# Moving two steps of the expert loop of a decoder layer to other engines, and one step earlier

## The chip, the cores and the metric

The kernel runs on one core of a Trainium2 chip. That core has five engines with instruction queues of their own: TensorE (PE), VectorE (DVE), ScalarE (ACT), GpSimd (POOL) and SyncE (SP, which here only issues DMAs). Each queue runs in order; the engines meet only through semaphores. The metric is the time of one execution on the device, in microseconds. Three executions of the kernel before took 1654.82, 1658.34 and 1659.83 us; the median is 1658.34 us.

## The reference, cut to what matters

The layer computes an indexed sparse attention branch and a retention branch, merges them, and then sends each of 1024 tokens (width 1024) to two experts out of 16 (four groups of four). The change touches only the expert part:

```
g_sel = argmax(t @ w_group + b_group)                       # one group for each token
top_v, top_i = top_k(expert logits of that group, 2)        # two experts in it
comb  = one_hot(expert_id) * softmax(top_v) * g_w
hg = einsum('td,edf->tef', t, w_gate)                       # D = 1024 -> FF = 256
hu = einsum('td,edf->tef', t, w_up)
act = silu(hg) * hu * comb
out = einsum('tef,efd->td', act, w_down)                    # 256 -> 1024
```

Everything is float32. The kernel gets that precision out of TensorE by splitting each operand into a rounded part and a rest: `hi` is the operand cast to `fp32r` (the form that TensorE multiplies at full rate), and `lo` is the operand minus `hi`. A product is then three matmuls: hi by hi, hi by lo, lo by hi.

## The kernel before, in words

The program is one block for each engine, written out by hand; the order of each queue is the order of the Python code. Before the expert loop come the projections, attention, retention, the merge and the router. The router sorts the 2048 (token, expert) pairs by expert into 31 tiles of 128 rows (`NTILE = 31`), so that each tile has one expert. `tile_at` deals the tiles to the loop's steps: even steps take tiles 0 to 15, odd steps the tiles from 16 on.

One step `i` of the loop computes one tile. Its weights are 3 MB (gate and up, 1 MB each, and down, 1 MB), held in `e_raw[i % 2]` as three parts of 128x2048: parts `j = 0` and `j = 1` are each half of the gate and up weights, part `j = 2` is the down weights. SP loads them (`load_expert`, lines 602 to 620). It skips the transfer where a tile has the same expert as the tile before it in that buffer (`fresh`), so part of the steps load nothing. A part can be loaded when its `lo` of two steps earlier has been made (`elo_done[j]`), and SP waits for the three parts in the order 0, 1, 2, then goes on to the next tile.

The stages of a tile, by engine:

- POOL gathers its 128 rows of activations (`gather_rows`, line 1821), four steps ahead, and stores the finished rows (`store_y`, line 1813).
- PE transposes the rows (`turn_rows`, line 898), multiplies gate and up (`gate_up`, 24 matmuls of 512 columns), transposes the activated rows (`turn_act`, line 920), and multiplies down (`down`, 12 matmuls). In the loop, `work(i)` on PE is `turn_act(i-1)`, `turn_rows(i+1)`, `gate_up(i)`, `down(i-1)`. The three matmuls of a product are issued at lines 643 to 645.
- ACT makes each `hi`: of the weights (`w_part`, line 1253, 128x2048), of the rows (`x_part`, line 1259), of the activated rows (`a_part`, line 1275); it computes the Silu (line 1289) and copies the finished tile from PSUM to `e_y` (`rows_out`, line 1264).
- DVE makes each `lo`: of the weights (`w_part`, line 1626), of the rows (`x_part`, line 1630), of the activated rows (`a_part2`, line 1635), and multiplies Silu by up (line 1653, `arow`).

`turn_act(i)` waits for `arow` of step `i` (`gu_read`), `down(i)` for `at_lo`, for `elo_done[2]` and for the copy of the tile before (`ey_read`). `gate_up(i)` waits for part 0 at its start and for part 1 in its middle. On ACT the casts of parts 0 and 1 of the next tile stand ahead of the Silu of this one:

```
x_part(i + 1)
w_part(i + 1, 0)
w_part(i + 1, 1)
act.wait_ge(gu_full, i.n + 1)
A(gated[:], ps[:, B_GU:B_GU + FF], ACT.Silu).then_inc(gu_silu, 1)
w_part(i, 2)
```

After the loop the tiles are gathered back to token order, added to the residual and stored.

Of the kernel before, what the change touches and what calls it, by code (L numbers as in the profile page):

```python
# [26 lines left out]
ALU = mybir.AluOpType  # L27
ACT = mybir.ActivationFunctionType
F32 = mybir.dt.float32
# [7 lines left out]
D = 1024  # L37
# [7 lines left out]
NG, EPG, NE, FF = 4, 4, 16, 256  # L45
# [31 lines left out]
NTILE = S * 2 // P + NE - 1  # L77
# [111 lines left out]
def each_step(work, last):  # L189

    for i in range(last + 1):
        work(Step(i))


def program(nc, w, scratch, out):
    ctx = ExitStack()
    with ctx:
        def sem(name):
            return ctx.enter_context(nc.semaphore(name))
# [5 lines left out]
        def sb(name, shape, dt=F32, at=None):  # L205
            n = 4 * int(np.prod(shape[1:]))
            off = place[0] if at is None else at
            if at is None:
                place[0] += (n + 31) // 32 * 32
            assert off + n <= nc.sbuf_usable_end, (name, off + n, nc.sbuf_usable_end)  # L210
            return nc.alloc_sbuf_tensor_at(name, shape, dt, offset=off)
# [27 lines left out]
        ps = ctx.enter_context(nc.psum_tensor("ps", [P, 8 * BANK], F32))  # L239
# [72 lines left out]
        e_raw = [sb(f"e_raw{i}", [P, W3], at=nt_at + i * 4 * W3) for i in range(2)]  # L312
        e_x = [sb(f"e_x{i}", [P, D], at=nt_at + 8 * W3 + i * 4 * D if i < 2 else wr_at + 16 * W3 + 16 * D + 16 * FF + (i - 2) * 4 * D)
               for i in range(NX)]
        e_y = [sb(f"e_y{i}", [P, D], at=nt_at + 8 * W3 + 8 * D + i * 4 * D) for i in range(2)]
        e_hi = [sb(f"e_hi{i}", [P, W3], F32R, at=wr_at + i * 4 * W3) for i in range(2)]
        e_lo = [sb(f"e_lo{i}", [P, W3], F32R, at=wr_at + (2 + i) * 4 * W3) for i in range(2)]
# [5 lines left out]
        at_hi = sb("at_hi", [P, 2, P], F32R, at=e_at + 16 * D + 8 * FF)  # L323
# [52 lines left out]
        ehi_done, elo_done = [sem(f"ehi_done{j}") for j in range(3)], [sem(f"elo_done{j}") for j in range(3)]  # L376
        exT_full, exT_hi, exT_lo = sem("exT_full"), sem("exT_hi"), sem("exT_lo")
        gu_full, gu_silu, gu_read = sem("gu_full"), sem("gu_silu"), sem("gu_read")
        eaT_full, eaT_hi, eaT_lo = sem("eaT_full"), sem("eaT_hi"), sem("eaT_lo")
        ey_full, ey_read, ey_out = sem("ey_full"), sem("ey_read"), [sem(f"ey_out{i}") for i in range(2)]  # L380
# [122 lines left out]
        B_XT, B_GU, B_AT, B_Y = 0, 2 * BANK, 3 * BANK, 4 * BANK  # L503
# [5 lines left out]
        def used(c):  # L509

            i, k = chunks[c]
            if k == KT - 1:
                b, n, _ = bk.at[(blocks[i][0], 7)]
                return full[b], n
            return chunk_used, i * (KT - 1) + k + 1

        def tile_at(i):

            return i.half + i.parity * ((NTILE + 1) // 2)
# [428 lines left out]
        def _(act):  # L950
# [245 lines left out]
            def a_part(n):  # L1196

                if n >= len(act_chunks):
                    return
                act.wait_ge(a_in[n % 2], 16 * (n // 2 + 1))  # L1200
                if n >= 2:
                    c = number["ba0"] * KT + n - 2
                    act.wait_ge(*used(c))
                nc.scalar.copy(a_hi[n % 2][:], a_raw[n % 2][:]).then_inc(a_hi_ready, 1)  # L1204
# [7 lines left out]
            for n, (name, k) in enumerate(act_chunks):  # L1212
                a_part(n + 1)
                hi(number["ba0"] * KT + n + NH - 1)
                if name == "br1":
                    mix_part(k)
# [29 lines left out]
            def w_part(i, j):  # L1246

                b = i.parity
                act.wait_ge(ew_in[b][j], (32, 32, 16)[j] * (i.half + 1))
                if i.reached(2):  # L1250
                    act.wait_ge(ey_full if j == 2 else gu_full, i.n - 1)
                ws = slice(j * 2048, (j + 1) * 2048)
                nc.scalar.copy(e_hi[b][:, ws], e_raw[b][:, ws]).then_inc(ehi_done[j], 1)  # L1253

            def x_part(i):
                act.wait_ge(exT_full, i.n + 1)
                if i.reached(2):
                    act.wait_ge(gu_full, i.n - 1)
                nc.scalar.copy(x_hi[i.parity][:].rearrange("p k q -> p (k q)"), ps[:, B_XT:B_XT + D]).then_inc(exT_hi, 1)
            def rows_out(i):  # L1260
                act.wait_ge(ey_full, i.n + 1)
                if i.reached(2):
                    act.wait_ge(ey_out[i.parity], 16 * i.half)
                nc.scalar.copy(e_y[i.parity][:], ps[:, B_Y:B_Y + D]).then_inc(ey_read, 1)
            for j in range(2):
                w_part(Step(0), j)
            act.wait_ge(n2_stored, 16 * NT)
            act.wait_ge(h_stored, 16 * NT)
            x_part(Step(0))

            def a_part(i):
                act.wait_ge(eaT_full, i.n + 1)
                if i.reached(1):
                    act.wait_ge(ey_full, i.n)
                nc.scalar.copy(at_hi[:].rearrange("p k q -> p (k q)"), ps[:, B_AT:B_AT + FF]).then_inc(eaT_hi, 1)

            def work(i):
                if i.reached(2):
                    rows_out(i - 2)
                if i.reached(1):  # L1280
                    a_part(i - 1)
                if not (i + 1).reached(NTILE):
                    x_part(i + 1)
                    w_part(i + 1, 0)
                    w_part(i + 1, 1)
                act.wait_ge(gu_full, i.n + 1)
                if i.reached(1):
                    act.wait_ge(gu_read, i.n)
                A(gated[:], ps[:, B_GU:B_GU + FF], ACT.Silu).then_inc(gu_silu, 1)
                w_part(i, 2)  # L1290
            each_step(work, NTILE - 1)
            rows_out(Step(NTILE - 2))
            a_part(Step(NTILE - 1))
            rows_out(Step(NTILE - 1))

        @block.vector
        def _(dve):
            seq = Seq(dve, s_dve)
            V = nc.vector
# [321 lines left out]
            def w_part(i, j):  # L1621

                b = i.parity
                dve.wait_ge(ehi_done[j], i.n + 1)
                ws = slice(j * 2048, (j + 1) * 2048)
                V.tensor_tensor(e_lo[b][:, ws], e_raw[b][:, ws], e_hi[b][:, ws].bitcast(F32), ALU.subtract).then_inc(elo_done[j], 1)  # L1626

            def x_part(i):
                dve.wait_ge(exT_hi, i.n + 1)
                V.tensor_tensor(x_lo[i.parity][:].rearrange("p k q -> p (k q)"), ps[:, B_XT:B_XT + D],  # L1630
                                x_hi[i.parity][:].rearrange("p k q -> p (k q)").bitcast(F32), ALU.subtract).then_inc(exT_lo, 1)

            def a_part2(i):
                dve.wait_ge(eaT_hi, i.n + 1)
                V.tensor_tensor(at_lo[:].rearrange("p k q -> p (k q)"), ps[:, B_AT:B_AT + FF],
                                at_hi[:].rearrange("p k q -> p (k q)").bitcast(F32), ALU.subtract).then_inc(eaT_lo, 1)

            dve.wait_ge(n2_stored, 16 * NT)
            dve.wait_ge(h_stored, 16 * NT)
            w_part(Step(0), 0)  # L1640
            x_part(Step(0))
            w_part(Step(0), 1)

            def work(i):
                if i.reached(1):
                    a_part2(i - 1)
                if not (i + 1).reached(NTILE):
                    x_part(i + 1)
                    w_part(i + 1, 0)
                dve.wait_ge(gu_silu, i.n + 1)  # L1650
                if i.reached(1):
                    dve.wait_ge(eaT_full, i.n)
                V.tensor_tensor(arow[:], gated[:], ps[:, B_GU + FF:B_GU + 2 * FF], ALU.mult).then_inc(gu_read, 1)
                if not (i + 1).reached(NTILE):
                    w_part(i + 1, 1)
                w_part(i, 2)
            each_step(work, NTILE - 1)
            a_part2(Step(NTILE - 1))
            dve.wait_ge(th_in, 16 * NT)
            for t in range(NT):  # L1660
                dve.wait_ge(ty_in[t % 3], 32 * (t // 3 + 1))
# [7 lines left out]
        def _(pool):  # L1669
            seq = Seq(pool, s_pool)  # L1670
            G = nc.gpsimd
# [139 lines left out]
            def store_y(i):  # L1811
                pool.wait_ge(ey_read, i.n + 1)
                pool.dma_start(y_dram[tile_at(i) * P:(tile_at(i) + 1) * P, :], e_y[i.parity][:]).then_inc(ey_out[i.parity], 16)

            def gather_rows(i):
                if i.reached(NTILE):
                    return
                if i.reached(NX):
                    pool.wait_ge(exT_full, i.n - NX + 1)
                n = tile_at(i)  # L1820
                G.indirect_dma_start(out=e_x[i.n % NX][:], out_offset=None, in_=n2_dram,
                                     in_offset=bass.IndirectOffsetOnAxis(ap=token[:, n:n + 1], axis=0)).then_inc(ex_in[i.n % NX], 16)
# [4 lines left out]
                gather_rows(Step(i))  # L1827

            def work(i):
                gather_rows(i + NX)  # L1830
                if i.reached(2):
                    store_y(i - 2)
# [50 lines left out]
```

## Time and profile before

| | |
|---|---|
| median of three runs | 1658.34 us |
| the profiled execution's own time | 1658.34 us |
| its span | 1656.5 us |
| PE busy | 1496.2 us, 90% |
| DVE busy | 1000.2 us, 60% |
| ACT busy | 730.7 us, 44% |
| POOL busy | 397.4 us, 24% |
| mean granted TensorE clock over the span | 0.952 |
| expert loop, first `turn_act` to last | 1305.3 to 1604.4 us |

A busy share is a mean over stages with different limits. The expert loop is the last fifth of the span; there DVE and ACT are far busier than their means, and POOL has little to do. Matmul ends are modelled, so PE busy is not PE at its peak.

### The profile page before, as it was taken

Reading aid. Unit: us, or ns where it says so; the run is one execution under the profiler, and the core shown is the slowest. Engines: PE = TensorE matmul, PEld = TensorE weight load, DVE = VectorE, ACT = ScalarE, POOL = GpSimd, SP = SyncE. Lnnn points to the kernel's source line nnn. Section 1 sums busy time; section 2 is a strip of 40 time slices with the busy share of each in tenths; the row PEclk is TensorE's granted clock in tenths of the full one; section 3 lists DMA queues with packets and bytes.
Section 4 is the critical chain, followed back from the end, with each engine's and each line's share of the span. In section 5 each row is a group of like instructions: output and inputs, shape, how many; then the busy total and the mean of one; then the engine's idle time right before and its main releaser. Section 6 shows DMA issues by size and latency. Waiting matters only on the chain.

```text
span 1656.5 us, 19621 instructions
## 1 busy us (share of the span) xinstructions
PE 1496.2 (90%) x7262; PEld 1230.9 (74%) x7262; DVE 1000.2 (60%) x1466; ACT 730.7 (44%) x1175; POOL 397.4 (24%) x367
## 2 busy tenths in 40 slices
PE   6989999997999878999999999999984789999980
PEld 5877888886888765676888878888861677778860
DVE  3339999999996856764000013356135777889964
ACT  5247123526233436765112233333132677788850
POOL 2310222363213261000222223222220212121104
PEclk9999999998999988999999999999997899999995
DMA  5200111131311121110211133443333768786668
GB/s 185 59 25 1 45 46 41 31 108 33 83 40 38 51 89 51 52 39 13 83 51 51 58 114 136 151 146 110 127 144 123 281 257 309 254 346 211 221 241 304
DMA packets 83500, 196.68 MB, mean 119 GB/s; under 512 B 10574, under 2 KB 32334, under 8 KB 81102
## 3 DMA queue, kind: packets, MB, share of 16 engines
q1 hardware_dynamic: 68430, 146.67, 27.0%
q0 software_dynamic: 11232, 40.90, 6.7%
q10 hardware_dynamic: 3744, 7.87, 1.3%
q8 instruction: 58, 0.95, 0.2%
q14 instruction: 36, 0.29, 0.1%
HBM read 198.55 MB, written 40.89 MB: 145 GB/s over the span
## 4 chain that ended last, share of the span: by engine, by line
PE 77%; DVE 9%; DMA 6%; ACT 4%; issue 3%; SPq 1%; POOL 1%; ACTq 0%; POOLq 0%; DVEq 0%
PE ps L643 21%; PE ps L645 21%; PE ps L644 21%; PE ps L842 3%; DMA e_raw<-in_w_up 3%; DVE dist L1359 2%; PE ps L832 2%; DVE e_lo L1626 1%; DMA t_y<-y_dram,slot 1%; PE ps L898 1%; PE ps L771 1%; PE ps L859 1%; ACT junk L1073 1%; DMA xin<-in_x 1%; PE ps L784 1%
## 5 line engine op out<-in xcount | busy, mean ns | idle before, releaser
L1691 POOL TENSOR_TENSOR w_lo<-w_raw,w_hi 128x512 fp32r<-128x512 f32 (+1 forms) x160 | 216.9, 1358 | 696.5 <-ACT w_hi L963 696.0
L963 ACT CAST w_hi<-w_raw 128x512 fp32r<-128x512 f32 (+1 forms) x160 | 97.5, 615 | 501.4 <-PE ps L645 465.4
L643 PE MATMUL ps<-w_hi,n_hi 128*128 128x512 f32 (+2 forms) x704 | 245.0, 348 | 8.7 <-POOL w_lo L1691 6.8
L645 PE MATMUL ps<-w_hi,n_lo 128*128 128x512 f32 (+2 forms) x704 | 243.4, 346 | 0.0
L644 PE MATMUL ps<-w_lo,n_hi 128*128 128x512 f32 (+2 forms) x704 | 243.2, 345 | 0.0
L1626 DVE TENSOR_TENSOR e_lo<-e_raw,e_hi 128x2048 fp32r<-128x2048 f32 x93 | 210.1, 2285 | 17.4 <-ACT e_hi L1253 16.4
L1472 DVE TENSOR_TENSOR a_lo<-a_raw,a_hi 128x1024 fp32r<-128x1024 f32 x32 | 40.1, 1255 | 291.1 <-ACT a_hi L1204 290.9
L1253 ACT CAST e_hi<-e_raw 128x2048 fp32r<-128x2048 f32 x93 | 176.2, 1915 | 49.8 <-DMA e_raw<-in_w_up 49.7
L1396 DVE MAX8 small<-dist 128x8 f32<-128x384 f32 (+5 forms) x192 | 171.8, 895 | 6.6
L643 PE MATMUL ps<-n_hi,w_hi 128*128 128x512 f32 x448 | 175.6, 392 | 0.0
L644 PE MATMUL ps<-n_lo,w_hi 128*128 128x512 f32 x448 | 174.7, 390 | 0.0
L645 PE MATMUL ps<-n_hi,w_lo 128*128 128x512 f32 x448 | 174.3, 389 | 0.0
L1397 DVE MATCH_REPLACE8 dist<-small,dist 128x384 f32<-128x384 f32 (+5 forms) x192 | 168.1, 876 | 0.0
L643 PEld LDWEIGHTS ps<-w_hi,n_hi 128*128 128x128 f32 x704 | 134.3, 191 | 28.3 <-POOL w_lo L1691 7.2
L644 PEld LDWEIGHTS ps<-w_lo,n_hi 128*128 128x128 f32 x704 | 134.1, 190 | 16.4
L645 PEld LDWEIGHTS ps<-w_hi,n_lo 128*128 128x128 f32 x704 | 134.0, 190 | 15.4
L643 PE MATMUL ps<-a_hi,w_hi 128*128 128x512 f32 x256 | 100.3, 392 | 3.0 <-issue 3.0
L643 PE MATMUL ps<-e_hi,x_hi 128*128 128x512 f32 x248 | 101.5, 409 | 0.0
L644 PE MATMUL ps<-a_lo,w_hi 128*128 128x512 f32 x256 | 100.3, 392 | 0.0
L645 PE MATMUL ps<-a_hi,w_lo 128*128 128x512 f32 x256 | 100.2, 391 | 0.0
L644 PE MATMUL ps<-e_lo,x_hi 128*128 128x512 f32 x248 | 98.1, 396 | 0.0
L645 PE MATMUL ps<-e_hi,x_lo 128*128 128x512 f32 x248 | 97.9, 395 | 0.0
(244 smaller groups left out, 2694.0 us busy)
## 6 DMA issues: line engine op xcount, KB each, us to landing
e_raw<-in_w_gate SPq DMA_DIRECT2D x62, 512.0 KB
e_raw<-in_w_up SPq DMA_DIRECT2D x62, 512.0 KB
e_raw<-in_w_down SPq DMA_DIRECT2D x31, 1024.0 KB
w_raw<-in_w_in SPq DMA_DIRECT2D x72, 256.0 KB, 2.7
y_dram<-e_y POOLq DMA_DIRECT2D x31, 512.0 KB, 4.0
a_raw<-att_dram SPq DMA_DIRECT2D x16, 512.0 KB, 3.5
a_raw<-ret_dram SPq DMA_DIRECT2D x16, 512.0 KB, 3.5
w_raw<-in_w_in SPq DMA_DIRECT2D x40, 128.0 KB, 2.4
```

The costliest lines, as they stand in the source:

```text
L643: mm(out, a[0], b[0], start=first, stop=False, skip_group_check=skip)
L644: mm(out, a[0], b[1], start=False, stop=False, skip_group_check=skip)
L645: return mm(out, a[1], b[0], start=False, stop=last, skip_group_check=skip)
L832: last = tr(bank(name)[:, kt % 4 * P:(kt % 4 + 1) * P], prob[h % 4][:, kt * P:(kt + 1) * P], ident)
L842: last = mm(bank(name), kvu[:, kt, DH:2 * DH], pT[:, kt, g], start=kt == 0, stop=kt == t)
L963: nc.scalar.copy(w_hi[c % NH][:, :width], w_raw[c % NR][:, :width]).then_inc(hi_ready, 1)
L1253: nc.scalar.copy(e_hi[b][:, ws], e_raw[b][:, ws]).then_inc(ehi_done[j], 1)
L1396: seq(V.max(m8, sc))
L1397: seq(V.match_replace(sc, m8, sc, TAKEN))
L1472: V.tensor_tensor(a_lo[n % 2][:], a_raw[n % 2][:], a_hi[n % 2][:].bitcast(F32), ALU.subtract).then_inc(a_lo_ready, 1)
L1626: V.tensor_tensor(e_lo[b][:, ws], e_raw[b][:, ws], e_hi[b][:, ws].bitcast(F32), ALU.subtract).then_inc(elo_done[j], 1)
L1691: G.tensor_tensor(w_lo[c % NH][:, :width], w_raw[c % NR][:, :width], w_hi[c % NH][:, :width].bitcast(F32), ALU.subtract).then_inc(lo_ready, 1)
```

## The change

It has four parts, all in the expert loop.

1. The `lo` of weight part 1 is made on POOL instead of DVE, as the first thing in each step of POOL's loop.
2. The copy of the finished tile from PSUM to `e_y` is made on DVE instead of ACT. It stands behind `arow`, and is of tile `i - 1` in step `i`.
3. Part 2 of the weights is cast (ACT) and subtracted (DVE) for tile `i + 1` in step `i`, not for tile `i`. With it `elo_done[2]`, for which SP's next load of part 2 waits, comes one step earlier.
4. The code ahead of the loop and behind it follows: part 2 of tile 0 is made first, and DVE copies the last tile.

```diff
@@ scalar @@
-            for j in range(2):
+            for j in range(3):
                 w_part(Step(0), j)
...
             def work(i):
-                if i.reached(2):
-                    rows_out(i - 2)
-                if i.reached(1):
-                    a_part(i - 1)
+                if i.reached(1):
+                    act.wait_ge(eaT_full, i.n)
+                    if i.reached(2):
+                        act.wait_ge(ey_full, i.n - 1)
+                    nc.scalar.copy(at_hi[:]..., ps[:, B_AT:B_AT + FF]).then_inc(eaT_hi, 1)
                 if not (i + 1).reached(NTILE):
                     x_part(i + 1)
                     w_part(i + 1, 0)
...
                 A(gated[:], ps[:, B_GU:B_GU + FF], ACT.Silu).then_inc(gu_silu, 1)
-                w_part(i, 2)
+                if not (i + 1).reached(NTILE):
+                    w_part(i + 1, 2)
@@ vector @@
+            def rows_out(i):
+                dve.wait_ge(ey_full, i.n + 1)
+                if i.reached(2):
+                    dve.wait_ge(ey_out[i.parity], 16 * i.half)
+                V.tensor_copy(e_y[i.parity][:], ps[:, B_Y:B_Y + D]).then_inc(ey_read, 1)
...
                 V.tensor_tensor(arow[:], gated[:], ps[:, B_GU + FF:B_GU + 2 * FF], ALU.mult).then_inc(gu_read, 1)
+                if i.reached(1):
+                    rows_out(i - 1)
                 if not (i + 1).reached(NTILE):
-                    w_part(i + 1, 1)
-                w_part(i, 2)
+                    w_part(i + 1, 2)
@@ gpsimd @@
             def work(i):
+                if not i.reached(NTILE):
+                    pool.wait_ge(ehi_done[1], i.n + 1)
+                    G.tensor_tensor(e_lo[i.parity][:, 2048:4096], e_raw[i.parity][:, 2048:4096], e_hi[i.parity][:, 2048:4096].bitcast(F32),
+                                    ALU.subtract).then_inc(elo_done[1], 1)
                 gather_rows(i + NX)
```

How the queues read now. First DVE in the middle of the loop, before: one step, from `at_lo` to the two subtractions at its end (the last one, into buffer 170, is of part 2 of the tile at hand).

```order
L1635 TENSOR_TENSOR at_lo<-ps,at_hi 128x256
L1630 TENSOR_TENSOR x_lo_175<-ps,x_hi_173 128x1024
L1626 TENSOR_TENSOR e_lo_171<-e_raw_161,e_hi_169 128x2048
L1653 TENSOR_TENSOR arow<-gated,ps 128x256
L1626 TENSOR_TENSOR e_lo_171<-e_raw_161,e_hi_169 128x2048
L1626 TENSOR_TENSOR e_lo_170<-e_raw_160,e_hi_168 128x2048
```

The same stretch of DVE's queue in the changed kernel (its line numbers are its own):

```order
L1627 TENSOR_TENSOR at_lo<-ps,at_hi 128x256
L1622 TENSOR_TENSOR x_lo_175<-ps,x_hi_173 128x1024
L1618 TENSOR_TENSOR e_lo_171<-e_raw_161,e_hi_169 128x2048
L1650 TENSOR_TENSOR arow<-gated,ps 128x256
L1634 COPY e_y_167<-ps 128x1024
L1618 TENSOR_TENSOR e_lo_171<-e_raw_161,e_hi_169 128x2048
```

Of the three 128x2048 subtractions of a step two are left, both of the next tile, with the copy of `e_y` between `arow` and the second.

POOL in the loop, before: a gather of rows (`e_x`) and a store (`y_dram`) for each step.

```order
L1821 DMA e_x_162<-n_dram,token 128x1024
L1813 DMA y_dram<-e_y_166 128x1024
L1821 DMA e_x_163<-n_dram,token 128x1024
L1813 DMA y_dram<-e_y_167 128x1024
L1821 DMA e_x_164<-n_dram,token 128x1024
```

POOL in the changed kernel, at the same place:

```order
L1831 TENSOR_TENSOR e_lo_170<-e_raw_160,e_hi_168 128x2048
L1820 DMA e_x_164<-n_dram,token 128x1024
L1812 DMA y_dram<-e_y_166 128x1024
L1831 TENSOR_TENSOR e_lo_171<-e_raw_161,e_hi_169 128x2048
L1820 DMA e_x_165<-n_dram,token 128x1024
```

Each step of POOL now begins with a subtraction that reads two tiles in SBUF. PE's queue is the same in both kernels.

## Rows read from the trace of the kernel before

**Rows 1.** Windows of the loop: length, busy us (instructions) by engine, clock, DMA, GB/s.
```profile
1305.00:1335.00 30.00, 28.22 (x138) 23.61 (x138) 25.25 (x18) 20.71 (x18) 6.06 (x5) 1.00 0.79 280
1515.00:1545.00 30.00, 30.00 (x148) 25.38 (x147) 27.67 (x21) 26.33 (x23) 5.79 (x7) 1.00 0.78 277
```

**Rows 2.** Waits from 1305 to 1605: total us, times, longest.
```profile
ACT e_hi L1253 <- DMA e_raw<-in_w_up: 33.4, 23, 4.3
...
PEld ps L920 <- DVE arow L1653: 17.7, 8, 4.7
```

**Rows 3.** Source line 920: ns min/median/max, first and last start.
```profile
L920 PE MATMUL ps<-cst,arow x62: 270/283/488, 1305.3 to 1604.5; 128*128 128x128 f32 x62
```

**Rows 4.** Timeline of one loop step: start, us, engine, line, operation.
```profile
1512.02 0.39 PE L920 MATMUL ps<-cst,arow 128*128 128x128 f32 x2
...
1512.22 1.01 ACT L1264 COPY e_y<-ps 128x1024 f32<-128x1024 f32 x1 [0.54 <-PE ps L645]
...
1513.39 1.03 ACT L1259 CAST x_hi<-ps 128x1024 fp32r<-128x1024 f32 x1
...
1514.30 1.93 ACT L1253 CAST e_hi<-e_raw 128x2048 fp32r<-128x2048 f32 x1
...
1514.98 1.21 DVE L1630 TENSOR_TENSOR x_lo<-ps,x_hi 128x1024 fp32r<-128x1024 f32 x1
1515.00 0.33 SPq L620 DMA_DIRECT2D e_raw<-in_w_down  x1
1516.27 2.29 DVE L1626 TENSOR_TENSOR e_lo<-e_raw,e_hi 128x2048 fp32r<-128x2048 f32 x1
...
1517.05 0.08 SPq L614 DMA_DIRECT2D e_raw<-in_w_gate  x1
...
1518.82 0.38 ACT L1289 ACTIVATE gated<-ps 128x256 f32<-128x256 f32 x1
...
1519.24 0.42 DVE L1653 TENSOR_TENSOR arow<-gated,ps 128x256 f32<-128x256 f32 x1 [0.68 <-ACT gated L1289]
1519.58 4.49 DVE L1626 TENSOR_TENSOR e_lo<-e_raw,e_hi 128x2048 fp32r<-128x2048 f32 x2
...
1521.35 0.40 PE L920 MATMUL ps<-cst,arow 128*128 128x128 f32 x2
```

**Rows 5.** Timeline of ACT: two casts in a row.
```profile
1307.65 3.75 ACT L1253 CAST e_hi<-e_raw 128x2048 fp32r<-128x2048 f32 x2
```

**Rows 6.** Source lines 1691 and 1769, both POOL.
```profile
L1691 POOL TENSOR_TENSOR w_lo<-w_raw,w_hi x160: 874/1293/2751, 23.1 to 1206.2; 128x512 fp32r<-128x512 f32 x152, 128x328 fp32r<-128x328 f32 x8
L1769 POOL TENSOR_TENSOR ro<-ro,gate x2: 4613/4614/4616, 337.5 to 407.8; 128x2048 f32<-128x2048 f32 x2
```

**Rows 7.** Timelines of DVE and POOL around 1131.
```profile
1130.46 1.23 DVE L1472 TENSOR_TENSOR a_lo<-a_raw,a_hi 128x1024 fp32r<-128x1024 f32 x1 [1.91 <-ACT a_hi L1204]
1131.60 1.78 DVE L1479 TENSOR_TENSOR sig<-sig,sig 128x512 f32<-128x512 f32 x1
1133.91 0.68 DVE L1479 TENSOR_TENSOR sig<-sig,sig 128x512 f32<-128x512 f32 x1
1131.02 1.81 POOL L1691 TENSOR_TENSOR w_lo<-w_raw,w_hi 128x512 fp32r<-128x512 f32 x1 [3.02 <-ACT w_hi L963]
```

**Rows 8.** Chain of waits: start, us, what; a late load, and the step after it.
```profile
1322.15 12.95 DMA e_raw<-in_w_up
...
1337.81 0.70 PE ps L920 x2
1338.52 1.71 PE ps L898 x8
...
1350.13 0.89 PE ps L898 x8
```

**Rows 9.** Windows across two waits of PE; the clock is the third number from the end.
```profile
1336.00:1344.00 8.00, 6.19 (x21) 5.39 (x22) 6.66 (x6) 7.60 (x8) 2.40 (x2) 0.57 0.93 366
1390.00:1394.00 4.00, 4.00 (x23) 3.44 (x22) 4.00 (x3) 4.00 (x5) 1.80 (x2) 1.00 0.28 113
```

More of the change, by code:

```diff
@@ L1259, in x_part @@
                 nc.scalar.copy(x_hi[i.parity][:].rearrange("p k q -> p (k q)"), ps[:, B_XT:B_XT + D]).then_inc(exT_hi, 1)
-            def rows_out(i):
-                act.wait_ge(ey_full, i.n + 1)
-                if i.reached(2):
-                    act.wait_ge(ey_out[i.parity], 16 * i.half)
-                nc.scalar.copy(e_y[i.parity][:], ps[:, B_Y:B_Y + D]).then_inc(ey_read, 1)
-            for j in range(2):
+            for j in range(3):
                 w_part(Step(0), j)
@@ L1269, in _, with work @@
             x_part(Step(0))
-            def a_part(i):
-                act.wait_ge(eaT_full, i.n + 1)
+            def work(i):
                 if i.reached(1):
[L1274 to L1278, printed above, removed]
-                    rows_out(i - 2)
-                if i.reached(1):
-                    a_part(i - 1)
+                    act.wait_ge(eaT_full, i.n)
+                    if i.reached(2):
+                        act.wait_ge(ey_full, i.n - 1)
+                    nc.scalar.copy(at_hi[:].rearrange("p k q -> p (k q)"), ps[:, B_AT:B_AT + FF]).then_inc(eaT_hi, 1)
                 if not (i + 1).reached(NTILE):
@@ L1289, in work @@
                 A(gated[:], ps[:, B_GU:B_GU + FF], ACT.Silu).then_inc(gu_silu, 1)
-                w_part(i, 2)
+                if not (i + 1).reached(NTILE):
+                    w_part(i + 1, 2)
             each_step(work, NTILE - 1)
-            rows_out(Step(NTILE - 2))
-            a_part(Step(NTILE - 1))
-            rows_out(Step(NTILE - 1))
+            act.wait_ge(eaT_full, NTILE)
+            act.wait_ge(ey_full, NTILE - 1)
+            nc.scalar.copy(at_hi[:].rearrange("p k q -> p (k q)"), ps[:, B_AT:B_AT + FF]).then_inc(eaT_hi, 1)
         @block.vector
@@ L1640, in _ @@
             w_part(Step(0), 0)
+            w_part(Step(0), 2)
             x_part(Step(0))
-            w_part(Step(0), 1)
             def work(i):
@@ L1653, in work @@
                 V.tensor_tensor(arow[:], gated[:], ps[:, B_GU + FF:B_GU + 2 * FF], ALU.mult).then_inc(gu_read, 1)
+                if i.reached(1):
+                    rows_out(i - 1)
                 if not (i + 1).reached(NTILE):
-                    w_part(i + 1, 1)
-                w_part(i, 2)
+                    w_part(i + 1, 2)
             each_step(work, NTILE - 1)
             a_part2(Step(NTILE - 1))
+            rows_out(Step(NTILE - 1))
             dve.wait_ge(th_in, 16 * NT)
```

## The prediction

> **What bounds the kernel now.** I read the page first, then windows over the expert loop, then the waits there, then one step of the timeline, and last every place where DVE and POOL work at once. PE is busy 90% of the span, so only time in which PE waits can be won. The windows show two regimes: from 1515 on PE is busy all 30.00 of 30 us, while from 1305 on it is busy 28.22, though no other engine has more work there [rows 1]. The first `turn_act` starts at 1305.3 and the last at 1604.5 [rows 3]: 30 steps, 299.2 us. An undisturbed step lasts 1521.35 - 1512.02 = 9.33 us [rows 4], the last one 0.89 less, since it has no `turn_rows` (that length is in [rows 8]). So 29 x 9.33 + 8.44 = 279.0 us is PE's own work, and 299.2 - 279.0 = 20.2 us is what the loop loses now.
>
> The loss begins with a load. ACT waits 23 times, 33.4 us, for `e_raw`, and PE's weight loads wait 8 times, 17.7 us, for `arow` [rows 2]: on ACT the Silu stands behind the cast of part 1, so a late load holds up Silu, `arow` and `turn_act`. The chain shows one, a load of 12.95 us that ends at 1335.1 with PE back only at 1337.81. Then the clock adds to it: from one `turn_rows` to the next takes 1350.13 - 1338.52 = 11.61 us, not 9.33, and the `turn_act` ahead of it 0.70 [rows 8] and not 0.39 [rows 4]. Together 2.6 us. The granted clock was 0.57 as a mean of that window, so mostly at the lower level of 1.2 GHz, against 1.00 after a wait that was shorter [rows 9].
>
> **A step's timetable.** With s the start of `turn_act` [rows 4]: the finished tile can be copied from s+0.20; `x_hi` runs s+1.37 to 2.40; the cast of part 0 starts at s+2.28; casts in a row start 1.84 apart (3.75 for two, 1.91 each) [rows 5], so without a late load part 1 is cast at s+6.03; Silu is s+6.80 to 7.18, `arow` s+7.22 to 7.64. DVE's 128x2048 subtraction takes 2.29 and the next starts 2.20 later; `x_lo` takes 1.21.
>
> **The change, part by part.**
>
> Loads. SP issues part 2 at s+2.98 and the next tile's part 0 at s+5.03 [rows 4]. That tile's cast of part 0 is due at the next step's s+2.28, 9.33 + 2.28 - 5.03 = 6.6 us later, less than the 12.95 us of rows 8. With part 2 subtracted a step earlier, SP passes its wait for it a step earlier. Part 0 can then be issued when its own buffer is free, about s+7.3 two steps ahead: 2 x 9.33 + 2.28 - 7.3 = 13.6 us. Part 1 follows POOL's subtraction, at about s+2.4: 9.33 + 4.1 - 2.4 = 11.0 us. I take the 20.2 us as gone; the other end is that all of it stays, and the nearest row, 12.95 us, says that a streak of loads can still be a little late.
>
> ACT loses the copy (1.01). It has 26.33 of 30 us busy in the full regime [rows 1], and is not what PE waits for there. Worth nothing by itself.
>
> DVE loses a subtraction (2.29) and gains a copy. No row has a DVE copy of 128x1024 from PSUM; `x_lo` reads as much from PSUM and takes 1.21, and I take that. ACT's 1.01 for the same copy is the lower bound; the upper one is twice as much, 2.4, and even that would fit into the slack below. By the Trainium skill (VectorE: DVE Perf Modes, The TRN2 errata), 120 + 1024 cycles at 0.96 GHz, an estimate of 1.19 us. The copy waits for s+0.20 and has the rest of DVE's step behind it: copy to 1.41, part 2 from 1.33 to 3.62, `at_lo` from 3.53, `x_lo` from 3.86, part 0 from 4.99 to 7.28, `arow` to 7.64. PE wants it at 9.33. So alone this also costs nothing, with 1.7 us to spare.
>
> POOL gains 31 subtractions of 128x2048. Its own 128x2048 operation with two inputs takes 4.61 [rows 6]. POOL's queue holds only a gather and a store besides, which fit into the rest of 9.33 and are needed steps later. Part 1 of a tile is needed in the middle of the next `gate_up`, so the 4.61 alone would be hidden too. Ahead of the loop POOL's first subtraction takes the place of one of 2.29 on DVE: at most 2.3 us, once, and nothing where `gate_up` still waits for `x_lo`; I take nothing.
>
> **The two together.** They are not independent. One case shows it [rows 7]: DVE subtracts from 1130.46 to 1131.69 with two SBUF inputs; POOL starts at 1131.02 and ends at 1132.83, 1.81 in place of its usual 1.29 [rows 6]. It ends 1.14 after DVE did: it ran nearly whole after DVE's end. DVE's next, issued at 1131.60, also of two SBUF inputs, takes 1.78 in place of 0.68 and ends 0.55 after POOL. So such operations exclude each other, but for 0.14 us that they save when they start behind the other. In this loop DVE's subtractions of the weights (`e_raw`, `e_hi`) and POOL's are of this kind; `at_lo`, `x_lo`, `arow` and the copy have at most one input in SBUF.
>
> The Trainium skill says the same and speaks against the change: a DVE instruction with two SBUF inputs and a GpSimd one that reads SBUF contend for a shared port, and the later one fully blocks (SBUF — State Buffer, Who interferes with whom). The trace agrees, by rows 7; without that rule the sum would be rival 1.
>
> POOL's operation must then lie between two of DVE's. With POOL behind part 0, the loop through both engines is: POOL ends 4.61 - 0.14 = 4.47 after DVE; part 2 on DVE 2.29 - 0.14 = 2.15 more; `at_lo`, `x_lo` to the start of part 0, 0.33 + 1.13 - 0.09 = 1.37; part 0, 2.29. Sum 10.28 us, 0.95 over PE's 9.33. DVE therefore slips by 0.95 a step. Right after a PE wait part 0 would start at about s+4.7, next at 5.65, next at 6.60, and POOL, ready at 6.03, now takes the port first. It holds it to 10.66, part 0 ends at 12.81, and `arow`, behind it on DVE, at 13.15. `turn_act` is at 13.2 and not 9.33, and PE has stood still for some 3.9 us. Then it begins anew.
>
> A wait of that length is nearest to the one of rows 8, so I take its 2.6 us of low clock. In the slow step (11.93) POOL ends before part 2 is due, and the slip starts one step later: 11.93 + 9.33 + 9.33 + 13.2 = 43.8 us for four steps, 10.95 a step. 28 such steps and the last two (9.33 + 8.44, where nothing is left to subtract for a next tile) are 306.6 + 17.8 = 324.4 us: 25.2 more than the 299.2 now, the 20.2 already counted as won. The last copy is 0.2 longer on DVE. The profiled execution took 1658.34 us, its span of 1656.5 and 1.8 around it, and it is also the median: 1658.3 + 25.4 = 1683.7, say 1684.
>
> **The rivals.**
> 1. The exclusion does not bite (POOL's long operation lets DVE in, or falls beside the one-input ones): PE sets each step at 9.33, 1658.3 - 20.2 = 1638. Against it: the case of [rows 7], and between two of DVE's subtractions there is no gap of 4.47 at a step of 9.33. This one is faster; it decides if the DVE loop with POOL in it stays below 9.33, 0.95 less than I find.
> 2. The exclusion without the clock: waits too short, or the clock stays up as after the short wait of rows 9. 9.33 + 9.33 + 13.2 = 31.9 for three steps, 10.62 a step: 28 x 10.62 + 17.8 - 299.2 = +16, 1674.
> 3. An even slip: POOL always lands behind part 0, because late loads hold its cast back, and each step is 10.28: 287.8 + 17.8 - 299.2 = +6.4, 1665.
> 4. The second step's tie goes to POOL (part 0 ready at 5.94, POOL at 6.03): 11.93 + 9.33 + 13.2 = 34.5 for three, 11.5 a step, +40.6, 1699.
> 5. The loads stay late beside the exclusion: 25 plus up to the 20.2, 1704 at most. For it: the windows with loads move 280 GB/s [rows 1] and a part needed 12.95 us. Against it: leads of 11 to 13.6 us, and a longer step gives more.
>
> **How the numbers follow.** The forecast 0.45; rival 1 0.08; 2 0.17; 3 0.12; 4 0.10; 5 0.08. Within 0.3% (5 us), about what a measurement of this kernel tells from no change, lie the lower edges of rival 3, where some of the saved load time comes on top: 0.06. Faster is rival 1 and a trace of 3: 0.09. Slower is the rest, 0.85. The range from 1660 to 1704 leaves out rival 1 and the edge of 3. The likeliest case's own range is 1676 to 1692.
>
> **What would show each step.** DVE's part 0 subtraction has a mean well over 2.29, with single ones near 6.8 (2.29 + 4.5), and POOL's a mean over 4.61; the step lengths repeat as two or three of 9.33 and a long one; PE waits of about 3.9 us before `turn_act`, released by `arow`, come some seven times, also in the last third, which has none now; the granted clock falls after them; ACT's waits for `e_raw` shrink below 10 us in total. Also in windows from 1515 on PE would no longer be full. If POOL's and DVE's subtractions keep 4.61 and 2.29 while they overlap, the central step is wrong and rival 1 holds. If PE's waits are short and even, rival 3; if ACT still waits 30 us, the step on loads.

## The result, and the profile after

The changed kernel takes 1687.59 us (median of four runs, 1687.44 to 1687.88), the kernel before 1659.09 us (median of four, the three of before among them). The ratio is 1.017, 95% interval 1.0138 to 1.0201: slower, by 28.5 us. The forecast was 1684, in a range of 1660 to 1704.

The page's busy times, to set beside the table of before:

```profile
PE 1507.3 (89%) x7262; PEld 1233.9 (73%) x7262; DVE 1020.4 (61%) x1466; ACT 701.2 (42%) x1144; POOL 590.8 (35%) x398
```

POOL has 193 us more, ACT 30 less. DVE lost 31 subtractions and gained 31 shorter copies, and still is 20 us busier: some of its instructions last longer than before. The operations show which; the columns are minimum, median and maximum in ns, then the first and the last start.

```profile
L1618 DVE TENSOR_TENSOR e_lo<-e_raw,e_hi x62: 2273/2293/6844, 1288.1 to 1629.6; 128x2048 fp32r<-128x2048 f32 x62
L1831 POOL TENSOR_TENSOR e_lo<-e_raw,e_hi x31: 4543/4915/6562, 1294.7 to 1625.1; 128x2048 fp32r<-128x2048 f32 x31
L1634 DVE COPY e_y<-ps x31: 1209/1225/1226, 1315.2 to 1641.2; 128x1024 f32<-128x1024 f32 x31
L920 PE MATMUL ps<-cst,arow x62: 270/286/492, 1305.6 to 1636.4; 128*128 128x128 f32 x62
```

A DVE subtraction of 2.29 us takes up to 6.84, and one on POOL up to 6.56. The last line answers [rows 3]: the 30 steps now take 1636.3 - 1305.6 = 330.7 us instead of 299.2, 31.5 more. The two profiled executions differ by 29.9 us (1688.26 and 1658.34), so the loss is all in the loop; from the last start of `turn_act` to the end of the span it is now 50 us and was 52.

Windows (length, busy us and count for PE, PE's weight loads, DVE, ACT and POOL, then clock, DMA share and GB/s), the same two as [rows 1] and one across a PE wait:

```profile
1305.00:1335.00 30.00, 28.75 (x138) 23.45 (x138) 25.62 (x17) 21.68 (x20) 28.47 (x9) 1.00 0.95 337
1515.00:1545.00 30.00, 26.04 (x124) 22.25 (x125) 23.90 (x18) 19.07 (x17) 19.45 (x8) 0.94 0.68 228
1337.00:1345.00 8.00, 5.70 (x20) 4.93 (x21) 7.46 (x7) 3.62 (x4) 3.36 (x2) 0.57 0.75 272
```

The stretch from 1515, in which PE was always busy, is disturbed now, although its loads are no heavier (228 against 277 GB/s). The waits from 1305 to 1605 answer [rows 2]:

```profile
ACT e_hi L1253 <- PE ps L645: 63.9, 27, 2.6
...
PEld ps L920 <- DVE arow L1650: 36.5, 14, 5.4
```

No wait of ACT for `e_raw` is left; it was 33.4 us. ACT waits in its place for `down` ahead of the early cast of part 2. PE's weight loads wait twice as long for `arow`, though this window ends before the changed loop does.

The step starts, taken from the starts of `turn_act` in the timeline, repeat in fours: 1529.72, 1539.05, 1548.55, 1563.39, 1574.15. So the steps are 9.33, 9.50, 14.84 and 10.76 us. This is the third of these, the long one, from just before it; first DVE's rows of the timeline (start, length in us, operation, idle time before it and its releaser):

```profile
1545.89 2.28 DVE L1618 TENSOR_TENSOR e_lo<-e_raw,e_hi 128x2048 fp32r<-128x2048 f32 x1
...
1550.57 4.23 DVE L1618 TENSOR_TENSOR e_lo<-e_raw,e_hi 128x2048 fp32r<-128x2048 f32 x1 [0.77 <-ACT e_hi L1253]
1554.72 0.41 DVE L1627 TENSOR_TENSOR at_lo<-ps,at_hi 128x256 fp32r<-128x256 f32 x1
1555.05 1.21 DVE L1622 TENSOR_TENSOR x_lo<-ps,x_hi 128x1024 fp32r<-128x1024 f32 x1
1556.18 6.82 DVE L1618 TENSOR_TENSOR e_lo<-e_raw,e_hi 128x2048 fp32r<-128x2048 f32 x1
1562.92 0.41 DVE L1650 TENSOR_TENSOR arow<-gated,ps 128x256 f32<-128x256 f32 x1
```

and POOL's of the same stretch:

```profile
1546.10 6.55 POOL L1831 TENSOR_TENSOR e_lo<-e_raw,e_hi 128x2048 fp32r<-128x2048 f32 x1
1552.81 2.86 POOL L1820 DMA_INDIRECT e_x<-n_dram,token  x1 [0.16 <-issue]
1555.66 0.59 POOL L1812 DMA_DIRECT2D y_dram<-e_y  x1
1556.26 4.58 POOL L1831 TENSOR_TENSOR e_lo<-e_raw,e_hi 128x2048 fp32r<-128x2048 f32 x1
```

POOL starts at 1546.10 while DVE subtracts until 1548.17, and ends at 1552.65, 4.48 after DVE. DVE's next subtraction, issued at 1550.57, ends at 1554.80, 2.15 after POOL. Then both start within 0.08 us of each other (1556.18 and 1556.26), POOL runs at its own 4.58, and DVE's part 0 takes 6.82. `arow` stands behind it, and PE, done with `down`, waits 4.91 us:

```profile
1563.39 0.70 PE L920 MATMUL ps<-cst,arow 128*128 128x128 f32 x2 [4.91 <-DVE arow L1650]
```

### The profile page after: what moved, and what is told of

The parts are those of the page before. It is cut to its first block, busy times and chain, and to the rows that moved or that the text cites. A ratio compares the mean times of both kernels' runs of the same rounds, so it can differ in the third digit from the quotient of the medians.

```text
span 1686.4 us, 19621 instructions
## 1 busy us (share of the span) xinstructions
PE 1507.3 (89%) x7262; PEld 1233.9 (73%) x7262; DVE 1020.4 (61%) x1466; ACT 701.2 (42%) x1144; POOL 590.8 (35%) x398
## 4 chain that ended last, share of the span: by engine, by line
PE 77%; DVE 10%; issue 5%; ACT 4%; DMA 2%; POOL 1%; ACTq 0%; SPq 0%; DVEq 0%; POOLq 0%
PE ps L643 22%; PE ps L644 21%; PE ps L645 21%; PE ps L842 3%; DVE dist L1351 2%; DVE e_lo L1618 2%; PE ps L832 2%; PE ps L898 2%; DMA t_y<-y_dram,slot 1%; ACT e_hi L1253 1%; PE ps L859 1%; ACT junk L1073 1%; DMA xin<-in_x 1%; PE ps L784 1%; PE ps L771 1%
## 5 line engine op out<-in xcount | busy, mean ns | idle before, releaser
L1618 DVE TENSOR_TENSOR e_lo<-e_raw,e_hi 128x2048 fp32r<-128x2048 f32 x62 | 194.2, 3134 | 22.9 <-ACT e_hi L1253 22.1
L1831 POOL TENSOR_TENSOR e_lo<-e_raw,e_hi 128x2048 fp32r<-128x2048 f32 x31 | 166.8, 5381 | 73.9 <-ACT e_hi L1253 73.2
```

The costliest lines, as they stand in the source:

```text
L1831: G.tensor_tensor(e_lo[i.parity][:, 2048:4096], e_raw[i.parity][:, 2048:4096], e_hi[i.parity][:, 2048:4096].bitcast(F32), ALU.subtract).th ...
```

## The experiments

Each was timed beside the kernel before on the same chip; the ratios are to it. The diffs are cut to what matters. The theory: subtractions of DVE and POOL with both inputs in SBUF exclude each other, and the loop through both is longer than PE's step.

**POOL's subtraction alone.** The kernel before, with only that part of the change:

```diff
-                if not (i + 1).reached(NTILE):
-                    w_part(i + 1, 1)
                 w_part(i, 2)                     # DVE
@@ gpsimd @@
+                if not i.reached(NTILE):
+                    pool.wait_ge(ehi_done[1], i.n + 1)
+                    G.tensor_tensor(e_lo[...2048:4096], e_raw[...], e_hi[...], ALU.subtract).then_inc(elo_done[1], 1)
```

> The kernel before with part 1 of the change alone: the subtraction of weight part 1 is on POOL; the copy stays on ACT and part 2 stays late. Theory (DVE's and POOL's subtractions exclude each other): the loop through both engines is still 10.3 us a step against PE's 9.33, so about every fourth step has a PE wait of 4 to 5 us and a DVE subtraction of near 6.8; the loads are as late as before, so 1680 to 1700 us. Rival (the loss in the changed kernel comes from what else it does: the cast of part 2 that now waits for the matmuls of down, and the copy on DVE): with these left out it is no slower than before, 1640 to 1660 us, and DVE's subtractions keep 2.29.

Measured: 1694.15 us, ratio 1.0212 (1.0181 to 1.0243). DVE's longest subtraction is 6.87:

```profile
L1626 DVE TENSOR_TENSOR e_lo<-e_raw,e_hi x62: 2276/2294/6869, 1288.0 to 1640.1; 128x2048 fp32r<-128x2048 f32 x62
```

This one part makes the kernel slower without the two others. In the last third its long steps are 13.4 and 13.8 us, and the slow ones behind them 12.0 to 12.1. The long step from 1543.33 is nearly the prediction's: DVE's part 0 starts 6.17 us into it, POOL's subtraction at 6.25, PE waits 3.92 us, and the step is 13.40.

```profile
1549.50 6.85 DVE L1626 TENSOR_TENSOR e_lo<-e_raw,e_hi 128x2048 fp32r<-128x2048 f32 x1
1549.58 4.61 POOL L1829 TENSOR_TENSOR e_lo<-e_raw,e_hi 128x2048 fp32r<-128x2048 f32 x1
1556.73 0.49 PE L920 MATMUL ps<-cst,arow 128*128 128x128 f32 x1 [3.92 <-DVE arow L1652]
```

**The exclusion taken away.** The changed kernel; DVE's weight subtractions read their second input from two unused PSUM banks, so this kernel leaves out the low halves (`lo`) of weight parts 0 and 2:

```diff
-                V.tensor_tensor(e_lo[b][:, ws], e_raw[b][:, ws], e_hi[b][:, ws].bitcast(F32), ALU.subtract)
+                V.tensor_tensor(e_lo[b][:, ws] as (2, 1024), e_raw[b][:, ws] as (2, 1024),
+                                ps[:, 6 * BANK:8 * BANK].unsqueeze(1).to_broadcast([P, 2, 2 * BANK]), ALU.subtract)
```

> The changed kernel, but DVE's two weight subtractions of a step read their second input from two unused PSUM banks instead of e_hi in SBUF (so the low part of weight parts 0 and 2 is left out); order, sizes and waits stay. Theory: with one SBUF input they no longer exclude POOL's, every step is 9.33 to 9.5 us, and the kernel takes 1638 to 1648 us, with POOL's subtraction at 4.6 and DVE's at 2.3. Rival (order and queue lengths are to blame): stays within 5 us of 1687.

Measured: 1637.16 us, ratio 0.9876 (0.9847 to 0.9906).

```profile
L1618 DVE TENSOR_TENSOR e_lo<-e_raw,ps x62: 2277/2286/2290, 1286.1 to 1576.6; 128x2048 fp32r<-128x2048 f32 x62
L1832 POOL TENSOR_TENSOR e_lo<-e_raw,e_hi x31: 4513/4612/4633, 1290.2 to 1572.1; 128x2048 fp32r<-128x2048 f32 x31
L920 PE MATMUL ps<-cst,arow x62: 270/284/386, 1303.6 to 1582.9; 128*128 128x128 f32 x62
```

Both engines keep their own durations in all 93 subtractions, and the loop takes 279.2 us, PE's own work. Order, sizes and waits are those of the changed kernel, so the exclusion and what follows from it cost 50 us, and the rest of the change gives 22.

**The early part 2 alone**, on the kernel before:

```diff
-            for j in range(2):
+            for j in range(3):
                 w_part(Step(0), j)               # ACT
...
-                w_part(i, 2)                     # ACT, DVE
+                if not (i + 1).reached(NTILE):
+                    w_part(i + 1, 2)
```

> The kernel before with part 3 of the change alone: weight part 2 is cast and subtracted one step earlier; all subtractions stay on DVE, the copy on ACT. Theory: the loads get their lead of 11 us and more and ACT's waits of 33 us for e_raw nearly vanish; Silu comes about 1 us later because the cast of part 2 now waits for down, which the step has room for: 1640 to 1650 us. Rival: ACT's queue (8.5 us of work and 2.4 us of waiting in 9.33) becomes the bound, steps of 9.8 us and more also where nothing is loaded, 1660 us or more.

Measured: 1637.07 us, ratio 0.9872 (0.9849 to 0.9894), better than either kernel. The loop is 279.2 us, all steps but the first and the last 9.32 to 9.34:

```profile
L920 PE MATMUL ps<-cst,arow x62: 270/282/388, 1306.6 to 1585.9; 128*128 128x128 f32 x62
```

**The copy alone**, on the kernel before: `rows_out` on DVE behind `arow`, as in the change, with DVE's three subtractions left.

> The kernel before with part 2 of the change alone: the copy of e_y is on DVE, which keeps its three subtractions. Theory: DVE's step is 3 x 2.20 + 0.33 + 1.13 + 0.34 + 1.15 = 9.55 us and starts with a wait for down, so 0.2 to 0.4 us over PE's 9.33 in each step, and the loads are late as before: 1663 to 1675 us. Rival: DVE has room (the late loads leave it idle anyway), 1655 to 1662 us.

Measured: 1681.75 us, ratio 1.0138 (1.0113 to 1.0164), above both expectations. Steps with little waiting for loads are 9.53 to 9.88 us, where 9.5 to 9.7 was worked out. But ACT's waits for the late loads grow from 33.4 to 57.3 us (total, times, longest; from 1305 to 1625, since this loop is longer):

```profile
ACT e_hi L1253 <- DMA e_raw<-in_w_up: 57.3, 26, 4.7
```

The expectation added the two losses. That they feed each other (a later subtraction lets SP issue the next load later) is my reading; no run takes it apart.

**Only SP's order.** The kernel before; SP loads parts 0 and 1 of tile i+1 ahead of part 2 of tile i:

```diff
-            each_step(load_expert, NTILE - 1)    # parts 0, 1, 2 of tile i
+            load_gu(Step(0)); load_down(Step(0)); load_gu(Step(1)); load_down(Step(1)); load_gu(Step(2))
+            for n in range(3, NTILE):
+                load_gu(Step(n))                 # parts 0 and 1
+                load_down(Step(n - 1))           # part 2
+            load_down(Step(NTILE - 1))
```

> The kernel before with nothing moved on any compute engine: only SP's order of loads is changed, from part 2 of tile i, then parts 0 and 1 of tile i+1, to parts 0 and 1 of tile i+1 first. Theory (the loss of 20 us in the loop before is nothing but loads issued 6.6 us ahead, behind SP's wait for part 2): every step becomes 9.33 us, ACT's waits for e_raw nearly vanish, 1637 to 1642 us, as with the early part 2 alone. Rival (the bandwidth of the loads is the limit, or the early cast of part 2 itself gave the gain): half of the loss or more stays, 1648 us or more.

Measured: 1638.7 us, ratio 0.9885 (0.9865 to 0.9904). So the 20 us of the loop before were the order in which SP waited, not bandwidth:

```profile
L934 PE MATMUL ps<-cst,arow x62: 270/282/385, 1305.6 to 1584.9; 128*128 128x128 f32 x62
```

**POOL always behind part 0.** The changed kernel with one wait more:

```diff
                     pool.wait_ge(ehi_done[1], i.n + 1)
+                    pool.wait_ge(elo_done[0], i.n + 1)
```

> The changed kernel, with POOL's subtraction made to wait also for DVE's subtraction of part 0 of the same tile, so that it never takes the port ahead of it. Theory: the loop part 0, POOL, part 2, at_lo, x_lo, part 0 is what each step takes, evenly, 2.29 + 4.65 + 2.15 + 1.37 = 10.46 us; PE's waits are about 1.1 us, the clock stays at its upper level, no subtraction of DVE is near 6.8: 28 x 10.46 + 17.8 = 310.7 us of loop, 1666 to 1676 us, some 15 us better than the changed kernel though POOL starts later. Rival (the long waits are the price of POOL's 4.6 us anyway, or PE's short waits lower the clock too): 1685 us or more.

Measured: 1672.81 us, ratio 1.0091 (1.0067 to 1.0116). From the third step to the last but one, each of the 27 is 10.57 to 10.59 us, against 10.46 worked out. PE's weight loads wait twice in a step: some 0.8 us for `arow`, where 1.1 was expected, and 0.7 for POOL's part 1 in the middle of `gate_up`. DVE's longest subtraction is shorter than the changed kernel's 6.84:

```profile
L1618 DVE TENSOR_TENSOR e_lo<-e_raw,e_hi x62: 2274/2292/4940, 1288.1 to 1612.2; 128x2048 fp32r<-128x2048 f32 x62
```

and two of the windows shown above:

```profile
1337.00:1345.00 8.00, 7.71 (x34) 6.03 (x33) 7.78 (x4) 5.36 (x6) 6.39 (x3) 1.00 0.60 199
1515.00:1545.00 30.00, 27.99 (x132) 22.08 (x132) 28.33 (x19) 21.25 (x18) 24.20 (x9) 1.00 0.71 238
```

The clock stays at 1.00 with short, even waits, and a later start of POOL makes the kernel 15 us faster than the changed one.

**Two halves.** The changed kernel with POOL's subtraction in two of 128x1024.

> The changed kernel with POOL's subtraction in two of 128x1024 (2.4 us each) in place of one of 128x2048. Theory: the port is free for DVE between the halves, so the gaps between DVE's subtractions (about 3 us around arow and the copy, 1.4 us around at_lo and x_lo) hold more of it, and a part 0 that comes second waits 2.4 us and not 4.6: 1645 to 1675 us. Rival (POOL's second half follows at once and keeps the port): no change, 1682 us or more, and DVE's longest subtraction stays near 6.8.

Measured: 1693.0 us, ratio 1.0218 (1.0191 to 1.0245). The rival is right. POOL's two halves together in the timeline:

```profile
1560.14 4.72 POOL L1832 TENSOR_TENSOR e_lo<-e_raw,e_hi 128x1024 fp32r<-128x1024 f32 x2
```

and DVE's part 0, issued 0.08 us earlier:

```profile
1560.06 6.96 DVE L1618 TENSOR_TENSOR e_lo<-e_raw,e_hi 128x2048 fp32r<-128x2048 f32 x1
```

The halves follow each other without DVE between them, and the second start adds 0.14 us.

**No subtraction on POOL.** The changed kernel with part 1 back on DVE, between the copy and part 2.

> The changed kernel with the subtraction of part 1 back on DVE: the copy on DVE and the early part 2 stay. Theory: DVE's queue is the bound, 3 x 2.20 + 0.33 + 1.13 + 0.34 + 1.15 = 9.55 us and its wait of 0.2 for down, 9.6 to 9.8 us a step, loads in time, PE's waits short: 1646 to 1655 us, so far less is lost than with POOL's part. Rival: with DVE over PE's step the waits add up as in the changed kernel, 1670 us or more.

Measured: 1647.24 us, ratio 0.9932 (0.9907 to 0.9957). The steps alternate between 9.57 and 9.73, DVE's queue being the bound. With the run of the copy alone it shows that the copy costs 10 us where the loads are in time (1647 against 1637) and 23 where they are late (1682 against 1659).

**Why the long step is 14.84 and not 13.2.** I first took ACT's early cast for the cause. The changed kernel with part 2 late again:

> The changed kernel with part 3 of the change taken back: part 2 of tile i is cast and subtracted in step i again, POOL's subtraction and DVE's copy stay. Theory (in the changed kernel PE's long waits are 4.95 us and not the 3.9 forecast because ACT's early cast of part 2 waits for down, which delays DVE's part 2 by 0.8 us and POOL's part 1 by 0.9): the long waits in the last third, where few loads disturb, are 3.7 to 4.2 us, but the loads are late again, so that the time is 1685 to 1705 us. Rival (the extra 1 us comes from the copy on DVE, or from the port): the long waits stay at 4.8 us or more.

Measured: 1701.02 us, ratio 1.0243 (1.0213 to 1.0272). PE's long waits in the last third are 4.99, 4.96 and 4.95 us, so they can be as long without the early cast. The run does not clear the cast, though: its loads are late again, and ahead of each of these three long steps a cast of part 1 waited for its load. Here POOL then starts 8.53 us into the step from 1537.37:

```profile
1543.90 1.92 ACT L1253 CAST e_hi<-e_raw 128x2048 fp32r<-128x2048 f32 x1 [0.60 <-DMA e_raw<-in_w_up]
```

The timeline of POOL in this run points to its own queue, which goes from one subtraction to the next without idle time; here in the long step behind it:

```profile
1550.69 2.88 POOL L1817 DMA_INDIRECT e_x<-n_dram,token  x1 [0.15 <-issue]
1553.57 0.59 POOL L1809 DMA_DIRECT2D y_dram<-e_y  x1
1554.16 4.58 POOL L1828 TENSOR_TENSOR e_lo<-e_raw,e_hi 128x2048 fp32r<-128x2048 f32 x1
```

So the store was moved off that queue (POOL's `store_y` is gone), and the changed kernel run once more beside it:

```diff
                 A(gated[:], ps[:, B_GU:B_GU + FF], ACT.Silu).then_inc(gu_silu, 1)
+                if i.reached(2):
+                    act.wait_ge(ey_read, i.n - 1)
+                    act.dma_start(y_dram[... tile_at(i - 2) ...], e_y[i.parity][:]).then_inc(ey_out[i.parity], 16)
```

> The changed kernel, with the store of the finished tile issued by ACT behind the Silu in place of by POOL (0.58 us each on POOL's queue). The run with a late part 2 kept waits of 4.95 us, so the cast of part 2 is not what makes them longer than the 3.9 forecast. Theory now: POOL's own queue does. In the step with the long wait its subtraction starts right behind a gather of 2.86 us and the store, at s+7.7 and 0.1 us within DVE's part 0, not when its cast is done at s+6.9. Without the store it starts 0.6 us earlier, the long step is 14.2 to 14.3 us and not 14.84, and the whole 3 to 6 us shorter than the changed kernel beside it. Rival (the start of POOL's subtraction does not matter, the port does): the long step stays 14.8.

> The changed kernel once more, on the same chip as the run with the store on ACT, to compare with: 1685 to 1690 us, the long step 14.84.

Measured: 1688.2 us (ratio 1.0169, 1.0152 to 1.0186) and 1686.89 (1.0166, 1.0149 to 1.0183). POOL's queue matters: with the store on ACT six long steps are 14.20 to 14.22 us, in the changed kernel beside it 14.83 to 14.87. The total did not follow, against my expectation. The six long steps save 3.8 us; the seven slow steps behind a long one take 80.2 us together against 77.4, so 2.8 come back. The granted clock of the same stretch (third number from the end), first with the store on ACT, then the changed kernel:

```profile
1420.00:1610.00 190.00, 168.52 (x771) 138.51 (x770) 160.01 (x105) 119.12 (x102) 127.72 (x33) 0.93 0.62 212
```
```profile
1420.00:1610.00 190.00, 166.13 (x770) 137.03 (x769) 161.86 (x104) 118.51 (x102) 138.75 (x51) 0.96 0.62 211
```

Waits of 4.32 in place of 4.95 us came with less clock (a mean over its two levels, 1.2 and 2.4 GHz), not more. Why is open. In all, the loop is 0.7 us shorter with the store on ACT, and the time behind it 2.1 us longer, which nothing resolves: the medians are 1.3 us apart and their intervals overlap.

The queue is not all of it. In the last long step of the changed kernel, from 1592.97, no row is left to gather, and POOL waits for the cast of part 1:

```profile
1596.03 3.72 ACT L1253 CAST e_hi<-e_raw 128x2048 fp32r<-128x2048 f32 x2
1599.84 4.57 POOL L1831 TENSOR_TENSOR e_lo<-e_raw,e_hi 128x2048 fp32r<-128x2048 f32 x1 [2.26 <-ACT e_hi L1253]
1606.95 0.53 PE L920 MATMUL ps<-cst,arow 128*128 128x128 f32 x2 [4.11 <-DVE arow L1650]
```

POOL starts 6.87 us into this step, and it lasts 13.98. In every such step PE goes on 7.1 to 7.2 us after POOL's start: 7.71 and 14.84 us in the long step shown above, 7.09 and 14.21 with the store on ACT, 6.87 and 13.98 here, 6.25 and 13.40 with POOL's subtraction alone. So POOL's start sets the length, and two things set that start: its own queue, and the cast of part 1 on ACT.

## Why the prediction came out as it did, step by step

- **The loads.** Forecast: the 20.2 us go, because the lead grows to 11 us and more. Right: ACT's waits for `e_raw` went from 33.4 us to none, and the early part 2 alone brings the loop to 279.2 us, where 279.0 was forecast as PE's own work. SP's order alone does the same.
- **DVE's copy, 1.21 us.** It took 1.225. That the rest of the queue has room for it was right in the changed kernel, where one subtraction left; with three on DVE it is not.
- **ACT, worth nothing by itself.** Its queue did not become the bound, but one wait was overlooked: the early cast of part 2 waits for `down` of the tile before in that buffer, so DVE's part 2 begins at 2.2 us in an undisturbed step and not at 1.33, after 0.77 of idle time, and the cast of part 1 ends at 7.0 us and not at 6.03. Without the exclusion this costs nothing (1637 us). Beside it, it is a part of the long step, below.
- **The exclusion.** Forecast from a single case in [rows 7]: each waits for the other's end, but for 0.14 us. This is the core of the prediction, and it was right. Measured in the loop: POOL ends 4.48 after DVE (forecast 4.47), DVE 2.15 after POOL (2.15). With the second input out of SBUF it is gone, and rival 1's 1638 is what that run gives, 1637. By the Trainium skill (SBUF — State Buffer, Who interferes with whom) a DVE instruction with two SBUF inputs contends with a GpSimd one that reads SBUF; both runs agree with it.
- **The loop of 10.28 us.** Forced into even steps it is 10.58.
- **The long step.** Forecast 13.2, with a wait of 3.9; measured 14.83 to 14.86 with waits of 4.91 to 4.97, seven long steps as forecast, the last of them 13.98 with 4.11. The step that failed is "POOL, ready at 6.03". I took POOL's gather as short; it takes 2.86 us when a two-input subtraction of DVE runs beside it, and with the store it holds POOL's subtraction back to 7.7 us in the step. Without a gather POOL still starts at 6.87 only, behind the cast of part 1, which ends at 6.8 since the cast of part 2 now stands ahead of it. So of the 1.6 us too little, about 0.9 are POOL's queue and 0.8 the cast. That queue is late because DVE's part 2 is, on whose end the gather waits: with POOL's subtraction alone part 2 ends at 4.8 us in the long step and POOL starts at 6.25, in the changed kernel they are 6.3 and 7.7. DVE's part 0 was forecast for 6.60 and came at 7.63, for the same reason. By the forecast POOL is 0.57 us ahead of part 0 there; in fact the two met within 0.08 us, so it is in part luck that the long step came where it was forecast.
- **The slow step behind it.** Forecast 11.93; measured 11.80 after the first long step, then 11.27 down to 10.76, and 11.08 after the last. I priced the clock by the largest case of before, [rows 8]; most were cheaper.
- **The sum.** 43.8 us for four steps were forecast, 9.33 + 9.50 + 14.84 + 10.76 = 44.4 measured. The last two terms missed by 1.6 and 1.2 in opposite directions, and the whole loop is 330.7 us against 324.4 forecast. The time behind it, for which 0.2 more was forecast, is 2 us shorter; no run shows why. That the total was only 4 us off is partly luck.
- **Rivals.** 3, an even slip, needs POOL always behind part 0, which the run with one more wait makes true: 1673, against 1665 in the forecast, which had left out 0.3 us in each step. 2 did not come: the step behind a long one was 1.4 to 2.5 us over 9.33. Nor did 4 and 5.

## What to carry to other kernels

Before a two-input elementwise operation goes from DVE to POOL to balance them, look in the trace for a pair of such operations that overlap, and add what DVE must not run beside it: here 4.6 us of POOL beside two times 2.3 of DVE, 9.2 in sum, did not fit into a step of 9.33, although each queue alone had room, because they must lie one behind the other with `at_lo` and `x_lo` between. When the exclusion can't be avoided, place the long operation where the other engine's critical instruction isn't behind it: one more wait won 15 us. And look at an in-order DMA queue for a wait that holds up loads that could go: changing SP's order alone, or subtracting one part earlier, was worth 20 us with no engine's work changed.

## What the runs showed of the hardware that I had not expected

- A gather issued by POOL is held up by a two-input subtraction of DVE too. In the changed kernel 20 of the 31 took 2.83 to 2.89 us, and the one at 1552.81 above ended 0.87 us after DVE's subtraction; with DVE's second input from PSUM, the same gathers in the same places took 0.94 to 1.23, 1.00 in the median. The store, a direct DMA of POOL, kept 0.6 us in both.
- Of two such subtractions that begin at nearly the same time, the one whose record starts first need not run first. DVE's part 0 began 0.08 us ahead of POOL's subtraction and waited for all of it (1556.18 and 1556.26); where it began 0.21 us ahead, POOL waited (1545.89 and 1546.10).
- Two POOL subtractions in a row kept DVE out across their boundary: beside the two halves DVE's took 6.96 us, beside the whole one 6.82.
- TensorE's clock did not follow the length of a wait in a simple way: after waits of 4.32 us it was granted 0.93 as a mean from 1420 to 1610, after waits of 4.95 us 0.96, and with POOL always behind part 0, where each step lasts 10.58 us in place of 9.33 and the matmuls stand still for some 0.4 us at a time, it was 1.00.
